# One gather of an expert's two rows in a retrieval layer, with the work beside it cut to pair size

## Chip, cores and metric

One Trainium2 chip, one of its cores. The metric is the device time of one execution in microseconds (us). Engines are called PE (TensorE), DVE (VectorE), ACT (ScalarE), POOL (GpSimd) and SP (SyncE).

## What is computed

A layer of a diffusion backbone works on 256 latent rows of 2048 channels. Its first half mixes tokens; the change leaves it alone. Its second half is a retrieval of single-neuron experts, then a gated residual and a layer norm:

```python
q = _normalize((hf @ p['peer_wq']).reshape(t, PEER_HEADS, PEER_DKEY))
s1 = einsum('thd,hkd->thk', q[..., :half], subkeys[:, 0])     # 8 heads, 128 keys
s2 = einsum('thd,hkd->thk', q[..., half:], subkeys[:, 1])
v1, i1 = top_k(s1, 16);  v2, i2 = top_k(s2, 16)
best_s, pos = top_k(v1[..., :, None] + v2[..., None, :], 16)  # of 256 sums
idx, gate = 128 * i1 + i2 at pos, softmax(best_s)             # 128 experts of a token
act = gelu(einsum('td,tkd->tk', h, p['peer_u'][idx]))
out = einsum('tk,tkd->td', act * gate, p['peer_v'][idx])
x   = layer_norm(alpha * x + gate2 * out)
```

`peer_u` and `peer_v` have 16384 rows of 2048 floats (8 KB). Each of 256 tokens reads 128 rows of each: 537 MB in all.

## The kernel before, in words

The retrieval stands in `block_ef` (from L1516). The tokens are two tiles of 128, the tokens of a tile on the 128 partitions. A **unit** is one tile and one head; there are 16 units, 0 to 7 for tile 0 and 8 to 15 for tile 1 (`PH` is 8). A unit has 16 chosen experts per token and is done in four **batches** (`h`) of four experts (`n`, `S` is 4). So there are 64 batches of four experts, 256 experts in all, and each expert is a different row of the tables on each partition.

For one batch, POOL gathers four U tiles into `u_slot` (in `u_rows`) and then four V tiles into `v_slot` (in `gates`), each by one indirect DMA of 128 rows of 8 KB (L1681 to L1689). A U gather waits until the dot product of the expert before in that slot is done (`u_free`), a V gather until PE is done with it (`v_free`); POOL works through this list in its order.

DVE's `batch` (L1938) waits for each U tile, forms its dot product with the token rows (`tensor_tensor_reduce`, L1943), copies the next batch's indices, and after the fourth waits for ACT's gelu of all four and multiplies by the gate (`co`, L1952). Then it does a third of the selection for the next unit: `rank_halves` (h 0), `rank_pairs` (h 1), `weigh` (h 2). ACT's `batch` (L1741) makes the gelu of the four dots and then four diagonal matrices (`dia`, L1754); there are eight of them, two sets by turns. PE's `batch` (L2127) multiplies each diagonal with its V tile into four PSUM banks: four matmuls of 512 columns for one expert, each seen as two records in the trace, summed over all experts of a tile.

Beside the batches run these: queries of later heads are projected in pieces of four matmuls on PE, one piece behind a batch, two at one place (`project_q`, L2082, places in `PIECES`, L1630), in units 0 to 3; DVE normalises groups of queries behind batch 1 of units 0, 2 and 4 (`normalise_queries`, L1851, called at L2033). In unit 7 PE spreads three rows (gate, norm scale and shift) over the partitions, one row of four matmuls behind each of the batches 0 to 2 (`spread_row`, L2134, called at L2189); from the second row on it waits at its start that ACT has copied the row before out of PSUM (`wide_a`). ACT makes that copy (L1794) behind all four diagonals of its batches 1, 2 and 3 of unit 7. In unit 8 DVE gates and finishes tile 0 behind batch 1 and batch 2 (`gate_ffn`, `finish`). The last batch of tile 1 is followed by `gate_last`, `finish` and the store.

## Time and profile before

| | us |
|---|---|
| median of 3 runs (3532.04 to 3535.64) | 3533.4 |
| the profiled execution | 3533.74 |
| its span, first to last instruction | 3532.0 |
| PE busy | 3271.1 |
| DVE busy | 1586.8 |
| POOL busy | 903.9 |
| ACT busy | 512.1 |

The first 2200 us are the token mixing, where PE is busy nearly all the time. The retrieval begins with the first gather at 2214 us and goes on to the end. A share of the DMA is the mean share of the core's 16 DMA engines; transfers overlap a little at their ends, so a full DMA reads 1.00 to 1.04. Times of a row are us from the start of the span.

### The profile page before, as it was taken

The page shows a single profiled execution, that of the slowest core. Times are in us where ns is not written, and L with a number is a line of the kernel's source. Part 1 is how long each engine was busy: PE and PEld are TensorE (multiplying, and loading weights), DVE is VectorE, ACT ScalarE, POOL GpSimd, SP SyncE. Part 2 cuts the span into 40 slices and gives each one's busy share as a digit, 9 for nine tenths or more (in the row PEclk, how much of TensorE's full clock was granted, in tenths as well). Part 3 has the DMA queues.
Part 4 walks back from the last instruction along what each step waited for, and adds up shares of the span by engine and source line. Part 5 has one row for each costly group of instructions (what it writes and reads, how often), then busy time and mean ns, then how long its engine had stood idle before and what let it go on. Part 6 is the DMA issues. An engine that isn't in the chain of part 4 may idle for free. (4 is left out here: it accounts for less than half of the span.)

```text
span 3532.0 us, 32337 instructions
## 1 busy us (share of the span) xinstructions
PE 3271.1 (93%) x11108; PEld 1984.7 (56%) x11108; DVE 1586.8 (45%) x2952; ACT 512.1 (14%) x1032; POOL 903.9 (26%) x612
## 2 busy tenths in 40 slices
PE   6999999999999999999999999898988888787887
PEld 2467667585857666788788854343433333333333
DVE  6544444344434444322100004656565667656564
ACT  2312212121212122101000001111111021101010
POOL 0011202020211112000000001455455555555553
PEclk9999999999999999999999999999998989888888
DMA  9754454545364544554544476999999999999997
GB/s 359 294 214 179 183 192 166 205 150 221 128 232 149 210 181 181 197 179 166 200 172 151 152 269 222 412 427 427 427 419 423 423 418 424 425 428 428 427 428 317
DMA packets 154087, 989.17 MB, mean 280 GB/s; under 512 B 17915, under 2 KB 30748, under 8 KB 46236
## 3 DMA queue, kind: packets, MB, share of 16 engines
q0 software_dynamic: 73728, 536.90, 36.1%
q1 hardware_dynamic: 69120, 424.88, 32.8%
q10 hardware_dynamic: 11168, 26.45, 1.9%
q8 instruction: 43, 0.70, 0.1%
q14 instruction: 28, 0.23, 0.0%
HBM read 969.06 MB, written 19.10 MB: 280 GB/s over the span
## 5 line engine op out<-in xcount | busy, mean ns | idle before, releaser
L2119 PE MATMUL ps<-gates,diagonal 128*128 128x512 f32 x2048 | 993.1, 647 | 204.4 <-ACT diagonal L1754 204.4
L1050 PE MATMUL ps<-mT,ring 128*128 128x256 f32 (+1 forms) x4096 | 1169.4, 446 | 1.1 <-PEq L217 1.1
L1050 PEld LDWEIGHTS ps<-mT,ring 128*128 128x128 f32 x4096 | 774.4, 190 | 389.6 <-issue 320.0
L2119 PEld LDWEIGHTS ps<-gates,diagonal 128*128 128x128 f32 x2048 | 420.7, 208 | 775.9 <-issue 636.5
L1943 DVE CUSTOM_DVE_ANT_0 u_rows<-u_rows,yhy 128x2048 f32<-128x2048 f32 x256 | 586.0, 2292 | 477.3 <-DMA u_rows<-in_peer_u_dram,expert_index 468.6
L1689 POOL DMA_INDIRECT gates<-in_peer_v_dram,expert_index x256 | 405.7, 1585 | 519.3 <-PE ps L2119 441.4
L1689 POOL DMA_INDIRECT u_rows<-in_peer_u_dram,expert_index x256 | 282.3, 1103 | 133.5 <-issue 129.9
L691 POOL TENSOR_TENSOR dd<-mask_f,dt_g 128x1024 f32<-128x1024 f32 x16 | 30.3, 1896 | 950.0 <-DVE dt_g L952 949.4
L1168 PE MATMUL ps<-mT,ring 128*128 128x256 f32 x1024 | 225.1, 380 | 0.7 <-PEq L639 0.7
L1501 PE MATMUL ps<-yss,ring 128*128 128x256 f32 x1024 | 223.6, 379 | 0.0
L1168 PEld LDWEIGHTS ps<-mT,ring 128*128 128x128 f32 x1024 | 193.2, 190 | 31.6 <-issue 6.3
L1501 PEld LDWEIGHTS ps<-yss,ring 128*128 128x128 f32 x1024 | 194.6, 190 | 26.5
L842 DVE SCALAR_TENSOR_TENSOR conv<-ps,tap_g,conv 128x510 f32<-128x510 f32 (+1 forms) x48 | 33.8, 704 | 346.8 <-ACT conv L706 346.8
L1748 ACT ACTIVATE gelu<-dot 128x4 f32<-128x4 f32 x64 | 13.1, 205 | 1068.4 <-DVE dot L1943 1068.4
L856 DVE SCALAR_TENSOR_TENSOR ada_sums<-ada_tiles,csil,ada_sums 128x1024 f32<-128x1024 f32 x120 | 154.0, 1283 | 4.0
L1480 DVE TENSOR_TENSOR t<-gates,ps 128x256 f32<-128x256 f32 x16 | 6.7, 422 | 311.7 <-PE ps L1501 311.7
L699 POOL TENSOR_TENSOR rows<-rows,cT 128x2048 f32<-128x2048 f32 x16 | 72.1, 4524 | 173.3 <-ACT rows L780 173.3
L1501 PE MATMUL ps<-yhy,ring 128*128 128x256 f32 x512 | 113.2, 379 | 0.0
L2093 PE MATMUL ps<-ring,mT 128*128 128x512 f32 x256 | 112.9, 594 | 0.0
L842 DVE SCALAR_TENSOR_TENSOR hyb<-ps,tap_g,hyb 128x255 f32<-128x255 f32 x48 | 23.1, 481 | 198.9 <-ACT hyb L706 198.9
L2068 PE MATMUL ps<-ring,mT 128*128 128x512 f32 x256 | 110.3, 592 | 1.8 <-PEq L1451 1.8
L706 ACT ACTIVATE conv<-ps,tap_g 128x512 f32<-128x512 f32 (+1 forms) x48 | 35.5, 741 | 518.4 <-PE ps L1050 517.3
(314 smaller groups left out, 2345.7 us busy)
## 6 DMA issues: line engine op xcount, KB each, us to landing
ring<-in_w_stream_dram SPq DMA_DIRECT2D x160, 1024.0 KB, 4.9
ada_tiles<-in_w_ada_dram SPq DMA_DIRECT2D x64, 1024.0 KB, 6.7
ring<-in_w_mix_dram SPq DMA_DIRECT2D x64, 768.0 KB, 4.1
ring<-in_w_mod_dram SPq DMA_DIRECT2D x32, 1024.0 KB, 11.6
ring<-in_w_out_dram SPq DMA_DIRECT2D x32, 1024.0 KB, 4.9
rows<-cum_rows_scratch SPq DMA_DIRECT2D x16, 1536.0 KB, 12.9
ring<-in_w_q_dram SPq DMA_DIRECT2D x16, 1024.0 KB, 8.3
hf_scratch<-hf ACTq DMA_DIRECT2D x8, 768.0 KB, 6.2
```

Source lines behind the costliest of these rows:

```text
L699: nc.gpsimd.tensor_tensor(rows[:, r, :, 0:T], rows[:, r, :, 0:T], cT[:].unsqueeze(1).to_broadcast([P, HPG, T]), ALU.mult).then_inc(ce, 1)
L706: nc.scalar.activation(dst, ps[:, k % 4, 0:n], ACT.Identity, bias=tap[:, ci, 3:4], scale=tap[:, ci, 1:2]).then_inc(mid, 1)
L842: nc.vector.scalar_tensor_tensor(view[:, :, 1:T], src[:, :, 0:T - 1], tap[:, ci, 0:1], view[:, :, 1:T], ALU.mult, ALU.add).then_inc(conv_v, 1)
L856: nc.vector.scalar_tensor_tensor(adas[:], adat[:, b, j, :], m.csil[:, k, 0:1], adas[:], ALU.mult, ALU.add).then_inc(ada_used, 1)
L1050: mm = nc.tensor.matmul(ps[:, k % 4, 0:n], m.ring[:, slot, kt * P:(kt + 1) * P], m.mT[:, kt, 0:n], start=(kt == 0), stop=(kt == KT - 1))
L1168: mm = nc.tensor.matmul(m.ps[:, k % 2, 0:T], m.ring[:, slot, kt * P:(kt + 1) * P], m.mT[:, kt, 0:T], start=(kt == 0), stop=(kt == KT - 1))
L1501: mm = nc.tensor.matmul(ps[:, 2 * b + (k >= HK), 0:T], m.ring[:, slot, kk * P:(kk + 1) * P], rhs, start=(k in (0, HK)), stop=(k in (HK - 1 ...
L1689: nc.gpsimd.indirect_dma_start(slots[n], None, table, bass.IndirectOffsetOnAxis(ap=idx[:, h % 2, n:n + 1], axis=0)).then_inc(into[n], 16)
L1943: nc.vector.tensor_tensor_reduce(out=u_slot[n], in0=u_slot[n], in1=h2[:, t, :], scale=1.0, scalar=0.0, op0=ALU.mult, op1=ALU.add, accum_ou ...
L2068: mm = nc.tensor.matmul(ps[:, 4 + n % 2, :], m.mT[:, k, t * P:(t + 1) * P], m.ring[:, slot, kk * CH:(kk + 1) * CH], start=(k == 0), stop=( ...
L2093: mm = nc.tensor.matmul(ps[:, 4 + t, :], m.mT[:, k, T + t * P:T + (t + 1) * P], m.ring[:, slot, kk * CH:(kk + 1) * CH], start=(k == 0), st ...
L2119: return nc.tensor.matmul(ps[:, 4 * t + b, :], dia[:, (h % 2) * S + n, :], v_slot[n][:, b * CH:(b + 1) * CH], start=first and n == 0, stop ...
```

## The change

U and V of an expert stand side by side in one table of 16384 rows of 16 KB, and one gather brings both. The 64 KB of slots per partition are four pair slots instead of four U and four V slots; a pair slot is given back by PE, behind the V product. Diagonals are four instead of eight. What was done once for a batch is done once for a pair: gelu, coefficient and diagonal. The selection is cut into parts behind the pairs. A query piece is cut into four quarters, one behind each pair; a row's spreading is cut the same way. Gating and finishing of tile 0 go into four chunks each behind the pairs of batches 2 and 3 of unit 8. The last batch gathers U and V apart again, by turns, from the same table seen as 8 KB halves. The diff, cut to its core:

```diff
-                with pool.Fori(0, UNITS) as u:
+                def gather(n, into, table, rows, done):
+                    pool.sem_inc(turns, 1)
+                    nc.gpsimd.indirect_dma_start(
+                        into, None, table, bass.IndirectOffsetOnAxis(ap=rows[:, n:n + 1], axis=0)).then_inc(done[n], 16)
+                def batch(u, h):
+                    pool.wait_ge(idx_v, NB * u + (h + 1))
+                    for n in range(S):
+                        pool.wait_ge(pair_free, TOPK * u + (S * h + n + 1))
+                        gather(n, pair[n], d.peer, idx[:, h % 2, :], pair_in)
...
+                pool.wait_ge(idx_v, NB * UNITS + 1)
+                halves = d.peer.rearrange("e (a n) -> (e a) n", a=2)
+                for n in range(S):
+                    pool.wait_ge(pair_free, TOPK * UNITS - S + n + 1)
+                    gather(n, u_half[n], halves, idx2[:, 0, :], pair_in)
+                    gather(n, v_half[n], halves, idx2[:, 1, :], last_in)
...
                 def batch(u, h, ...):                                  # ACT
-                    act.wait_ge(u_free, TOPK * u + (S * h + 2 * S))
-                    nc.scalar.activation(gel[:], dot[:], ACT.Gelu_apprx_tanh).then_inc(gel_a, 1)
-                    act.wait_ge(co_v, NB * u + (h + 1))
                     for n in range(S):
-                        if not first:
-                            act.wait_ge(v_free, TOPK * u + (S * h + n + 1 - S))
-                        nc.scalar.activation(dia[:, (h % 2) * S + n, :], m.ident[:], ACT.Copy, scale=co[:, n:n + 1]).then_inc(dia_a, 1)
+                        act.wait_ge(dot_v, TOPK * u + (S * h + n + 1))
+                        nc.scalar.activation(gel[:, n:n + 1], dot[:, n:n + 1], ACT.Gelu_apprx_tanh).then_inc(gel_a, 1)
+                        act.wait_ge(co_v, TOPK * u + (S * h + n + 1))
+                        act.wait_ge(pair_free, TOPK * u + (S * h + n + 1))
+                        nc.scalar.activation(dia[:, n, :], m.ident[:], ACT.Copy, scale=co[:, n:n + 1]).then_inc(dia_a, 1)
...
                 def batch(u, t, h, last=False, beside=None):           # DVE
                     for n in range(S):
-                        v.wait_ge(u_in[n], 16 * step + 16)
+                        v.wait_ge(pair_in[n], 16 * step + 16)
                         nc.vector.tensor_tensor_reduce(...)
-                    v.wait_ge(gel_a, step + 1)
-                    v.wait_ge(dia_a, S * step)
-                    nc.vector.tensor_tensor(co[:], gel[:], gate[:, span(TOPK * u + S * h, S)], ALU.mult).then_inc(co_v, 1)
+                        v.wait_ge(gel_a, S * step + (n + 1))
+                        v.wait_ge(dia_a, S * step + (n + 1 - S))
+                        nc.vector.tensor_tensor(co[:, n:n + 1], gel[:, n:n + 1], gate[:, span(TOPK * u + (S * h + n), 1)], ALU.mult).then_inc(co_v, 1)
+                        if h == 0 and n < 3:
+                            rank_halves(u + 1, n)
+                        elif h == 1:
+                            rank_pairs(u + 1, n)
+                        elif h == 2 and n == 2:
+                            weigh(u + 1)
+                        if beside is not None:
+                            beside(n)
...
+                    batch(PH, 1, h, beside={2: gate_first, 3: finish_first}.get(h))
...
                 def batch(u, t, h, ..., pieces=(), spread=None):       # PE
                     for n in range(S):
                         await_row(u, h, n)
                         for b in range(4):
                             mm = row_product(u, t, h, n, b, first, last)
-                        mm.then_inc(v_free, 1)
+                        mm.then_inc(pair_free, 1)
+                        for piece in pieces:
+                            project_q(*piece, quarters=range(n, n + 1))
+                        if spread is not None:
+                            spread_row(spread, n)
-                def spread_row(n):
-                    if n == 0:
+                def spread_row(n, b):
+                    if n == 0 and b == 0:
                         pe.wait_ge(rows2_in, 48)
                         pe.wait_ge(sc_a, len(PAIRS))
-                    else:
+                    elif b == 0:
                         pe.wait_ge(wide_a, n)
-                    for b in range(4):
-                        mm = nc.tensor.matmul(ps[:, 4 + b, :], m.ones[0:1, :], m.ring[0:1, n, b * CH:(b + 1) * CH], start=True, stop=True)
-                    mm.then_inc(wide_pe, 1)
+                    mm = nc.tensor.matmul(ps[:, 4 + b, :], m.ones[0:1, :], m.ring[0:1, n, b * CH:(b + 1) * CH], start=True, stop=True)
+                    if b == 3:
+                        mm.then_inc(wide_pe, 1)
...
                 for u in range(SPLIT, PH):
                     for h in range(NB):
-                        batch(u, 0, h, last=(u == PH - 1 and h == NB - 1))
-                        if u == PH - 1 and h < 3:
-                            spread_row(h)
+                        batch(u, 0, h, last=(u == PH - 1 and h == NB - 1), spread=h if u == PH - 1 and h < 3 else None)
```

ACT's copies of the spread rows and DVE's `normalise_queries` stand where they stood. The table is put together outside the kernel.

## Rows read from the trace of the kernel before

**Rows 1.** The page's slices: DMA share in tenths, and what it moved
```profile
DMA  9754454545364544554544476999999999999997
GB/s 359 294 214 179 183 192 166 205 150 221 128 232 149 210 181 181 197 179 166 200 172 151 152 269 222 412 427 427 427 419 423 423 418 424 425 428 428 427 428 317
```

**Rows 2.** DMA view, 3100 to 3400: packets; queue, packets, MB, share
```profile
DMA packets 17606, 128.21 MB, mean 427 GB/s; under 512 B 1956, under 2 KB 1956, under 8 KB 1956
...
q0 software_dynamic: 17606, 128.21, 101.1%
```

**Rows 3.** Timeline of one batch: start, us, engine, line, operation [idle, releaser]
```profile
3098.57 2.29 DVE L1943 CUSTOM_DVE_ANT_0 u_rows<-u_rows,yhy 128x2048 f32<-128x2048 f32 x1 [8.66 <-DMA u_rows<-in_peer_u_dram,expert_index]
...
3105.92 2.29 DVE L1943 CUSTOM_DVE_ANT_0 u_rows<-u_rows,yhy 128x2048 f32<-128x2048 f32 x1 [0.15 <-DMA u_rows<-in_peer_u_dram,expert_index]
...
3108.68 0.16 DVE L1952 TENSOR_TENSOR coefficient<-gelu,expert_gate 128x4 f32<-128x4 f32 x1 [0.46 <-ACT gelu L1748]
3108.96 1.28 ACT L1754 ACTIVATE diagonal<-ident,coefficient 128x128 f32<-128x128 f32 x4 [0.49 <-DVE coefficient L1952]
...
3109.49 16.76 PE L2119 MATMUL ps<-gates,diagonal 128*128 128x512 f32 x32 [3.93 <-ACT diagonal L1754]
...
3118.20 2.29 DVE L1943 CUSTOM_DVE_ANT_0 u_rows<-u_rows,yhy 128x2048 f32<-128x2048 f32 x1 [9.35 <-DMA u_rows<-in_peer_u_dram,expert_index]
```

**Rows 4.** Timeline: a batch's row products, the V gathers they release
```profile
3089.87 15.69 PE L2119 MATMUL ps<-gates,diagonal 128*128 128x512 f32 x32 [3.93 <-ACT diagonal L1754]
...
3099.50 2.17 POOL L1689 DMA_INDIRECT gates<-in_peer_v_dram,expert_index  x1 [2.50 <-PE ps L2119]
3102.94 1.19 POOL L1689 DMA_INDIRECT gates<-in_peer_v_dram,expert_index  x1 [1.26 <-PE ps L2119]
3106.37 2.66 POOL L1689 DMA_INDIRECT gates<-in_peer_v_dram,expert_index  x1 [2.24 <-PE ps L2119]
```

**Rows 5.** DMA view, 3507.89 to 3507.91: the last 4-byte packet alone
```profile
q0 software_dynamic: 1, 0.00, 2.8%
```

**Rows 6.** DMA view of 26.77 to 30.3, where all packets have 16 KB
```profile
q1 hardware_dynamic: 95, 1.56, 103.5%
```

**Rows 7.** The tile `gates`: V gathers, from issue to landing
```profile
DMA to landing us min/median/max: 5.9/12.5/16.8
```

**Rows 8.** Start: POOL's timeline; the other queue, 2200 to 2300
```profile
2248.90 0.94 POOL L1689 DMA_INDIRECT gates<-in_peer_v_dram,expert_index  x1 [10.85 <-PE ps L2119]
...
q1 hardware_dynamic: 1152, 8.39, 21.6%
```

**Rows 9.** The end: PE's last products, DVE's first gating
```profile
3501.74 16.90 PE L2119 MATMUL ps<-gates,diagonal 128*128 128x512 f32 x32 [3.21 <-ACT diagonal L1754]
...
3513.53 0.69 DVE L1987 TENSOR_TENSOR ring<-ring,ps 128x512 f32<-128x512 f32 x1 [12.28 <-PE ps L2119]
```

**Rows 10.** Unit 7: ACT's copies (line view), PE's spreading (timeline)
```profile
L1794 ACT COPY ring<-ps x3: 1842/1865/1865, 2829.8 to 2871.9; 128x2048 f32<-128x2048 f32 x3
...
2846.04 4.46 PE L2142 MATMUL ps<-ring,ones 1*128 1x512 f32 x8
```

**Rows 11.** PE's timeline, query stage: products behind idle time
```profile
2265.16 15.68 PE L2119 MATMUL ps<-gates,diagonal 128*128 128x512 f32 x32 [6.77 <-ACT diagonal L1754]
...
2287.32 14.00 PE L2119 MATMUL ps<-gates,diagonal 128*128 128x512 f32 x32 [2.61 <-ACT diagonal L1754]
```

**Rows 12.** Stretch, us; PE, PEld, DVE, ACT, POOL busy; clock, DMA share, GB/s
```profile
3071.00:3073.00 2.00, 2.00 (x4) 0.83 (x3) 1.85 (x13) 1.70 (x3) 1.39 (x3) 0.50 1.03 434
```

**Rows 13.** DVE's timeline, units 0 and 2: last `rank_pairs` part, next dot
```profile
2268.81 0.76 DVE L1919 TENSOR_TENSOR mT<-mT,best_index_f 128x256 f32<-128x256 f32 x2
...
2277.39 2.29 DVE L1943 CUSTOM_DVE_ANT_0 u_rows<-u_rows,yhy 128x2048 f32<-128x2048 f32 x1
...
2435.60 0.76 DVE L1919 TENSOR_TENSOR mT<-mT,best_index_f 128x256 f32<-128x256 f32 x2
...
2442.77 2.27 DVE L1943 CUSTOM_DVE_ANT_0 u_rows<-u_rows,yhy 128x2048 f32<-128x2048 f32 x1
```

More of the change, by code:

```diff
@@ L1739, in exps, with batch @@
                     nc.scalar.activation(ex[:], arg[:], ACT.Exp).then_inc(ex_a, 1)
-                def batch(u, h, first=False, last=False):
+                def batch(u, h, last=False, root_0=False):
                     if h == 2 and not last:
@@ L1773, in _ @@
                     for h in range(NB):
-                        batch(u, h, u == 0 and h == 0)
+                        batch(u, h)
                         if u in GROUPS_AT:
@@ new lines, in rank_halves @@
+                def rank_halves(unit, part):
+                    if part == 0:
+                        n = cs.inc(nc.vector.tensor_copy(scan, scores[:, span(2 * unit, 2), :]))
+                        after(n, 0)
+                        for a in range(2):
+                            cs.inc(nc.vector.max(best[:, a, 0:8], scan[:, a, :]))
+                    elif part == 1:
+                        after(cs.now(), 1)
+                        for a in range(2):
+                            cs.inc(nc.vector.max_index(bidx[:, a, 0:8], best[:, a, 0:8], scan[:, a, :]))
+                            cs.inc(nc.vector.match_replace(scan2[:, a, :], best[:, a, 0:8], scan[:, a, :], -3.0e38))
+                    else:
+                        after(cs.now(), 2)
+                        for a in range(2):
+                            n = cs.inc(nc.vector.max(best[:, a, 8:16], scan2[:, a, :]))
+                        after(n, 3)
+                        for a in range(2):
+                            cs.inc(nc.vector.max_index(bidx[:, a, 8:16], best[:, a, 8:16], scan2[:, a, :]))
@@ new lines, in batch @@
+                        v.wait_ge(pair_in[n], 16 * step + 16)
+                        nc.vector.tensor_tensor_reduce(out=u_half[n], in0=u_half[n], in1=h2[:, t, :], scale=1.0, scalar=0.0,
+                                                       op0=ALU.mult, op1=ALU.add, accum_out=dot[:, n:n + 1]).then_inc(dot_v, 1)
+                        if n == 0 and last and h == NB - 2:
+                            for a in range(2):
+                                nc.vector.tensor_scalar(idx2[:, a, :], eidx[:, UNITS * TOPK - S:], 2.0, float(a), ALU.mult, ALU.add).then_inc(idx_v, 1)
+                        elif n == 0 and not (last and h == NB - 1):
+                            nc.vector.tensor_copy(idx[:, 1 - h % 2, :], eidx[:, span(TOPK * u + (S * h + S), S)]).then_inc(idx_v, 1)
@@ L1969, in modulate_rows @@
                     v.wait_ge(h2_p, 5)
[L1970 to L1980 removed]
+                    nc.vector.memset(idle[:, 8:9], 0.0).then_inc(pair_free, S // 2)
                 def gate_last():
@@ L2019, in _ @@
                 v.wait_ge(sc_a, 1)
-                rank_halves(0)
-                rank_pairs(0)
-                v.wait_ge(u_free, S)
+                for n in range(3):
+                    rank_halves(0, n)
+                for n in range(4):
+                    rank_pairs(0, n)
                 nc.vector.tensor_copy(idx[:, 0, :], eidx[:, 0:S]).then_inc(idx_v, 1)
@@ L2080, in turn_h2, with project_q @@
                         mm.then_inc(h2_pe, 1)
-                def project_q(c, kq, t):
-                    if kq == 0:
+                def project_q(c, kq, t, quarters=range(4)):
+                    if kq == 0 and 0 in quarters:
                         if c == 0:
@@ L2090, in project_q @@
                     slot = await_tile(pe, m, START_Q, 4 * c + kq)
-                    for kk in range(4):
+                    for kk in quarters:
                         k = 4 * kq + kk
@@ L2176, in _ @@
                     for h in range(NB):
-                        batch(u, 0, h, first=(u == 0 and h == 0))
+                        batch(u, 0, h, first=(u == 0 and h == 0), pieces=PIECES.get((u, h), ()))
                         done, new = turns_at(u, h)
```

208 lines of the change are left out of this document (98 added, 110 removed).

## The prediction, as it stood before the result

> **What bounds the kernel now.** I read the slices of the page first: from the slice in which the retrieval starts the DMA engines are at nine tenths or more in every slice up to the last, at 412 to 428 GB/s [rows 1]. The DMA view of 300 us in the middle says the same more sharply: share 101.1%, 128.21 MB, 427 GB/s [rows 2]. Then one batch in the timeline: DVE's first dot products of two batches start 19.63 us apart, each released by a gather's landing [rows 3]. A batch moves 8 gathers, so one gather of 1 MiB takes 2.45 us of the DMA. DVE, ACT, POOL and PE all wait within the batch; PE's products take 15.69 to 16.76 of the 19.63 us [rows 3, 4]. So the retrieval runs at the pace of the transfers, and nothing that makes an engine faster there can help. The change can win in two ways only: fewer us per byte, or less time at the two ends. It loses wherever the queue of gathers runs dry, which it now hardly does.
>
> **The packets.** The 8 KB packets: 1.011 x 16 engines x 300 us are 4853 us; less 1956 small ones of 9 ns (2.8% of 16 x 20 ns, rows 5) this is 4835 us for 15650, so 309.0 ns each [rows 2, 5]. A load with 16 KB packets, 95 of them: 1.035 x 16 x 3.53 / 95 = 615 ns [rows 6]. Two short ones less a long one is 3 ns, and one completion packet of 9 ns goes with each pair. A pair has 8 rows on an engine: 8 x 3 + 9 = 33 ns, times 256 pairs = 8 us saved. The ends: nothing, if the gather cuts a row in two; 9 ns for each packet that falls away, as if all of a 4-byte packet's time were fixed, 9 x 9 x 256 = 21 us. I take **-8**, nearest to the row of 16 KB packets, which is a plain load; the trace of before has no gather of such rows. A pair's transfer is then about 4.9 us.
>
> **The way round of a pair slot.** This is the new thing to price. Before, a U slot came free behind its dot product, 2.3 us after landing. Now both halves come free behind the V product. From landing: dot to the start of PE's product 3.57 us (3105.92 to 3109.49) [rows 3]; the product of one expert 3.43, the distance of the V gathers that PE releases; PE's end (3089.87 + 15.69) to POOL's start at 3106.37 is 0.81 [rows 4]; POOL's start to the first byte between 0.94, the shortest descriptor writing [rows 8], and 3.45, the shortest landing 5.9 [rows 7] less 2.45 of transfer. I take 2.5, between the two. Sum 10.3 us. Three other slots give the DMA 3 x 4.9 = 14.7 us of work meanwhile, so the plain batch has 4.4 us to spare and stays at the transfers' pace. Chunks of gating (three operations of 0.69 us for one pair [rows 9]) raise DVE's 2.9 us of a pair (dot to coefficient, rows 3) to 5.0, a few tenths over 4.9 for eight pairs; the 4.4 us hide it. If that cover were gone they would cost 1 to 2 us. The parts of the selection and the query quarters (0.9 us of PE, a fourth of 3.43) are hidden by the same cover. So are 192 more gelus, since ACT is busy a seventh of the span. These edits count 0.
>
> **A wait moved forward: the spread rows in unit 7.** This is the costliest line. PE's `spread_row` waits at its first matmul for `wide_a`, ACT's copy of the row before. ACT makes that copy behind all four diagonals of its own batch h. Before, PE asked for it behind all four products of batch h, when those diagonals were long made. Now PE asks behind the *first* pair of batch h, while the copy needs the dot products of pairs 1, 2 and 3, which have not landed. Queued behind PE's wait are the products of these three pairs; they hold three slots, and POOL, which goes by order, waits for the first of them. Count from the landing of pair 0: pair 3 lands at 14.7; its diagonal is ready 3.4 us later (3105.92 to 3108.96, and a fourth of 1.28) [rows 3], at 18.1; the copy takes 1.87 [rows 10], 20.0; the first matmul of the spread row a fourth of 4.46 [rows 10], 21.1; pair 1's product 3.43, 24.5. PE has then idled 12 us. Behind idle times of 4 to 7 us a batch's products took 15.7 to 16.8 us, behind 2.6 us they took 14.0 [rows 3, 4, 11], and the granted clock in such a start is 0.50, the 1.2 GHz level [rows 12]: I add 2.2 for the restart, 26.7. POOL 0.8 and the way to the first byte 2.5: 30.0. The DMA had pair 0's refill and ran dry at 4 x 4.9 = 19.6. So it stands 10.4 us; without the restart and with 0.94, 6.7; with 2.8 and 3.45, 11.9. It happens for row 1 and for row 2, each time from a slot cycle that has recovered: **+21** (13 to 24). Row 0 waits for no copy, and after batch 3 the copy comes behind the diagonals again, as before.
>
> **The query groups.** `normalise_queries` is still done in one go. From the start of the last part of `rank_pairs` to the next dot DVE needs 8.6 us in unit 0 and 7.2 in unit 2 [rows 13]; unit 4 has four query tiles like unit 2 and I give it the same. With the 2.9 from dot to coefficient of the pair before it, the next dot comes 11.5 and 10.1 us after the last one, instead of 4.9: late by 6.6 and 5.2. Before, eight slots hid this. Now 4.4 us are hidden; PE stands meanwhile, and I add the restart of 2.2. That gives 4.4 + 3.0 + 3.0 = **+10** (0 to 15: no restart and a spare of 6 us leave almost nothing).
>
> **The start.** PE finishes the earlier query pieces before its first product, and the first slot comes back only at 2248.9 [rows 8]. Before, U slots had been refilled by then. Eight megabytes of pairs and part of 8.39 MB of query weights [rows 8] fill most of these 35 us at 420 GB/s: I take **+1** (0 to 3).
>
> **The end.** The last U tile lands 2.45 us ahead of the last V tile, so its product may start 1.1 us after the last landing, cold. Before, the last landing was at 3507.9 [rows 5] and PE, started cold at 3501.74, had the first bank ready at 3513.5 [rows 9], 5.6 us later. With four records for a bank at half clock (3.4 us) the first bank would be ready at about 4.9. I take **0** (-1 to +2).
>
> **The sum** is made against the profiled execution: 3533.7 - 8 + 21 + 10 + 1 + 0 = 3557.7, or 24 us more. It is 0.3 us above the median of 3533.4, so the median would be about 3557.5. About 0.2%, 7 us, is what a measurement here can tell from no change.
>
> **The rivals.** *Longer packets pay, the waits are hidden* (faster). If the fixed part of a packet is all of 9 ns, the transfers give back 21 us, and if PE's wait for the copy and DVE's groups stay within the cover, nothing is lost: 3533.7 - 21 + 1 = 3514. It decides where the dry time of the queue stays below what the packets save. For it: the DMA is the bound in every row. Against: 615 ns for 16 KB, and three landings between PE's wait and the copy.
>
> *The change costs as much as it brings.* If only one of the two copy waits shows, or the way round is shorter than I think so that the query groups are covered: 3533.7 - 8 + 10 + 1 = 3537, within 0.2%.
>
> *The way round is too long in every batch* (much slower). With PE at half clock in each pair the product takes 6.9 instead of 3.43 and the way round 13.7 of 14.7; any DVE part or descriptor writing beside a dot (2.66 instead of 0.94 us, rows 4 and 8) then exceeds it. It decides at 14.7 us. At 0.5 to 1 us for each of 64 batches this is 32 to 64 us more, about 3600. Against it: PE's pauses would be 1.5 us, and a batch behind a pause of 2.6 us took 14.0 us [rows 11], as at full clock. The Trainium skill, "TensorE: Matmul & The Clock Gate", section "HAM oscillation — how this bites in real kernels", tells of kernels whose waits between bursts of matmuls put the clock back to half for every tile; by that rule this rival would be the outcome, and the trace bears it out for pauses of 4 us, not for short ones.
>
> *A row of 16 KB is cut in two.* Then the 8 us are not won: 3566, within the forecast's own range.
>
> **How the numbers follow.** Forecast 0.66 (3540 to 3580: the ends of the terms, -8 to 0 of packets, 13 to 24, 4 to 15, 0 to 3, -1 to 2), faster rival 0.09, no change 0.15, much slower 0.10. The range leaves out the first and the last of these rivals: 3526 to 3580. Slower by over 0.2%: 0.66 + 0.10 = 0.76; within: 0.15; faster: 0.09.
>
> **What would show it.** In the DMA's slices of the changed kernel two gaps of some 10 us in unit 7, behind the first spread matmuls, with PE waiting for ACT's copy; shorter dips behind batch 1 of units 0, 2 and 4; elsewhere a full DMA with batches some 0.1 us shorter. The packet count of the gathers falls from 73728 to about half if a row is one packet. I am wrong if unit 7 shows no gap, or if plain batches take longer than 19.6 us.

## The result, and the profile after

The changed kernel takes 3574.4 us (median; 3572.0 to 3577.3), the kernel before 3533.2 (3532.0 to 3535.6) beside it: a ratio of 1.0115, 95% interval 1.0103 to 1.0128, or 41 us slower. The forecast was 3557.5, 24 us slower. The profiled execution after the change took 3577.3 us with a span of 3575.6, so between the two profiled executions there are 43.6 us.

The page of the kernel after, its slices and the queue of the gathers, to be held against [rows 1]; each slice is 89 us:

```profile
DMA  9754554535354454544644486999999979999997
GB/s 356 300 200 180 179 198 172 209 138 226 136 221 176 181 189 171 208 164 159 229 150 150 155 311 243 386 431 405 430 399 430 392 315 413 431 431 431 425 431 316
...
q0 software_dynamic: 37440, 536.89, 35.4%
```

Where nothing disturbs it, the retrieval is faster than before (431 GB/s in a slice, against 412 to 428). But four slices stand out: 405 and 399 GB/s, which hold the query groups of units 2 and 4, and 392 and 315, which hold unit 7. (The group of unit 0 lies in the slice with 386, where the retrieval starts.) The queue of the gathers has 37440 packets instead of 73728 for the same bytes: a row of 16 KB is one packet.

The DMA view of 3100 to 3400 us, the stretch of [rows 2], in the kernel after:

```profile
DMA packets 8848, 128.72 MB, mean 429 GB/s; under 512 B 992, under 2 KB 992, under 8 KB 992
...
q0 software_dynamic: 8848, 128.72, 100.4%
```

128.72 MB against 128.21. Pair for pair it is clearer. Each of the 16 DMA engines ends its part of a gather with a small completion packet; taking the middle one of the 16 as the landing, the landings are 4.8625 us apart in the median, against twice 2.453 before. That is 43.5 ns for each of 252 pairs, 11.0 us in all. A 16 KB packet takes 611 ns, an 8 KB packet 309.

Now the first gap, in the timeline of the kernel after (start, duration, engine, line; in brackets the idle time before it and what ended it). Line 2184 is the spread row, 2156 a pair's product, 1807 ACT's copy of the row before, 1765 a diagonal, 1685 a gather's issue, 1960 a dot product:

```profile
2837.37 2.29 DVE L1960 CUSTOM_DVE_ANT_0 u_rows<-u_rows,yhy 128x2048 f32<-128x2048 f32 x1 [1.99 <-DMA u_rows<-in_peer_dram,expert_index]
...
2840.76 3.70 PE L2156 MATMUL ps<-u_rows,diagonal 128*128 128x512 f32 x8
...
2845.28 0.94 POOL L1685 DMA_INDIRECT u_rows<-in_peer_dram,expert_index  x1 [3.73 <-PE ps L2156]
...
2854.80 0.40 ACT L1765 ACTIVATE diagonal<-ident,coefficient 128x128 f32<-128x128 f32 x1 [0.35 <-DVE coefficient L1972]
2855.11 1.85 ACT L1807 COPY ring<-ps 128x2048 f32<-128x2048 f32 x1
2856.79 2.29 DVE L1960 CUSTOM_DVE_ANT_0 u_rows<-u_rows,yhy 128x2048 f32<-128x2048 f32 x1 [0.27 <-DMA u_rows<-in_peer_dram,expert_index]
...
2857.00 2.07 PE L2184 MATMUL ps<-ring,ones 1*128 1x512 f32 x2 [12.54 <-ACT ring L1807]
2859.00 5.99 PE L2156 MATMUL ps<-u_rows,diagonal 128*128 128x512 f32 x8
...
2864.92 1.12 PE L2184 MATMUL ps<-ring,ones 1*128 1x512 f32 x2
2865.80 0.94 POOL L1685 DMA_INDIRECT u_rows<-in_peer_dram,expert_index  x1 [19.59 <-PE ps L2156]
2865.97 3.70 PE L2156 MATMUL ps<-gates,diagonal 128*128 128x512 f32 x8
...
2873.71 2.29 DVE L1960 CUSTOM_DVE_ANT_0 u_rows<-u_rows,yhy 128x2048 f32<-128x2048 f32 x1 [13.35 <-DMA u_rows<-in_peer_dram,expert_index]
```

PE stands for 12.54 us until ACT's copy has ended, then needs 2.07 and 5.99 us for what takes 1.12 and 3.70 a few us later. POOL, which needs that product for the next slot, has no gather to issue for 19.59 us. DVE's next row lands 13.35 us late. The same happens again 35 us on (12.72 us of PE, 5.68 for the product). Two landing intervals are 18.30 and 18.80 us instead of 4.86: 27.4 us.

The same stretch by windows (from:to, length, PE busy, granted clock, DMA share, GB/s):

```profile
2836.00:2844.00 8.00, 7.91 (x18) 1.00 1.01 432
2844.00:2856.00 12.00, 0.47 (x2) 0.61 0.89 382
2856.00:2864.00 8.00, 7.00 (x9) 0.52 0.00 0
2864.00:2872.00 8.00, 8.00 (x18) 1.00 0.59 221
```

For these 8 us no byte moves, and PE works off what holds the slots at 0.52 of its clock, the 1.2 GHz level but for a moment. Windows cut at the last completion packet of the last gather and at the first packet of the next show the whole of the dry time, and what stands at its two ends:

```profile
2854.60:2856.50 1.90, 0.00 (x0) 0.50 0.08 30
2856.50:2867.45 10.95, 10.45 (x16) 0.67 0.00 0
2867.45:2868.85 1.40, 1.40 (x5) 1.00 1.12 304
```

No gather packet moves for 11.0 us, and none for 10.8 at the second wait. The landings are late by more than that, 13.4 and 13.9 us: the middle engine had done its part of the last gather 1.7 and 2.3 us before the last one had (the share of 0.08 is the stragglers'), and it began the next 0.8 us after the first one.

The other loss, the query group of unit 0, in the timeline after; lines 1867 to 1877 are the normalisation (compare [rows 13]):

```profile
2274.87 2.29 DVE L1960 CUSTOM_DVE_ANT_0 gates<-gates,yhy 128x2048 f32<-128x2048 f32 x1 [0.32 <-DMA gates<-in_peer_dram,expert_index]
...
2279.23 2.06 DVE L1867 BATCH_NORM_STATS2 q_stats<-mT 128x6 f32<-128x256 f32 x6
...
2284.15 2.03 DVE L1877 TENSOR_SCALAR mT<-mT,q_mv,q_rstd 128x256 f32<-128x256 f32 x6
...
2286.09 2.28 DVE L1960 CUSTOM_DVE_ANT_0 u_rows<-u_rows,yhy 128x2048 f32<-128x2048 f32 x1
...
2289.30 5.82 PE L2156 MATMUL ps<-u_rows,diagonal 128*128 128x512 f32 x8 [3.71 <-ACT diagonal L1765]
...
2295.94 1.84 POOL L1685 DMA_INDIRECT u_rows<-in_peer_dram,expert_index  x1 [12.40 <-PE ps L2156]
...
2304.79 2.29 DVE L1960 CUSTOM_DVE_ANT_0 u_rows<-u_rows,yhy 128x2048 f32<-128x2048 f32 x1 [7.39 <-DMA u_rows<-in_peer_dram,expert_index]
```

From one dot product to the next 11.2 us pass; the product behind it runs cold, that is in part at the lower clock (5.82 us), and a landing comes 6.9 us late. Units 2 and 4 lose 5.0 and 6.7 in the same way: 18.6 us together.

The account: -11.0 + 27.4 + 18.6 = 35 of 43.6 us. The first packet of the gathers moves 1.5 us later, ahead of any wait for a slot (in kernels 5 and 6 below, with the same gathers, it is 3.3 and 0.1 us), and the tail is 0.3 us longer. The remaining 7 us lie in ten single intervals of 5.2 to 7.4 us in units 7 to 9 and 13, less 5.6 us in such intervals before. Two of them stand behind gathers whose issue took 3.03 and 2.24 us in place of 0.94 (at 2811.47 and 3385.07 us); I did not follow them all.

### The profile page after: what moved, and what is told of

Read it like the earlier page. It is cut to its first block and busy times, and to the rows that moved or that the text cites. A ratio compares the mean times of both kernels' runs of the same rounds, so it can differ in the third digit from the quotient of the medians.

```text
span 3575.6 us, 32604 instructions
## 1 busy us (share of the span) xinstructions
PE 3246.5 (91%) x11108; PEld 1944.7 (54%) x11108; DVE 1616.9 (45%) x3154; ACT 571.2 (16%) x1224; POOL 493.3 (14%) x360
## 3 DMA queue, kind: packets, MB, share of 16 engines
q0 software_dynamic: 37440, 536.89, 35.4%
q1 hardware_dynamic: 69120, 424.88, 32.5%
## 5 line engine op out<-in xcount | busy, mean ns | idle before, releaser
L2156 PE MATMUL ps<-gates,diagonal 128*128 128x512 f32 x1024 | 481.6, 615 | 128.5 <-ACT diagonal L1765 128.3
L2156 PE MATMUL ps<-u_rows,diagonal 128*128 128x512 f32 x1024 | 486.6, 620 | 113.5 <-ACT diagonal L1765 113.4
L2156 PEld LDWEIGHTS ps<-gates,diagonal 128*128 128x128 f32 x1024 | 188.7, 193 | 419.5 <-ACT diagonal L1765 221.0
L2156 PEld LDWEIGHTS ps<-u_rows,diagonal 128*128 128x128 f32 x1024 | 191.4, 195 | 401.2 <-issue 253.0
L1960 DVE CUSTOM_DVE_ANT_0 u_rows<-u_rows,yhy 128x2048 f32<-128x2048 f32 x128 | 293.3, 2292 | 247.3 <-DMA u_rows<-in_peer_dram,expert_index 245.3
L1960 DVE CUSTOM_DVE_ANT_0 gates<-gates,yhy 128x2048 f32<-128x2048 f32 x128 | 293.4, 2292 | 188.7 <-DMA gates<-in_peer_dram,expert_index 183.8
L1685 POOL DMA_INDIRECT u_rows<-in_peer_dram,expert_index x126 | 132.7, 1053 | 604.3 <-PE ps L2156 531.5
L1501 PEld LDWEIGHTS ps<-yss,ring 128*128 128x128 f32 x1024 | 194.6, 190 | 26.4
L1685 POOL DMA_INDIRECT gates<-in_peer_dram,expert_index x126 | 132.6, 1052 | 488.9 <-PE ps L2156 331.5
L691 POOL TENSOR_TENSOR dd<-mask_f,dt_g 128x1024 f32<-128x1024 f32 x16 | 30.3, 1896 | 950.0 <-DVE dt_g L952 949.3
L2128 PE MATMUL ps<-ring,mT 128*128 128x512 f32 x256 | 119.8, 594 | 0.0
L1765 ACT ACTIVATE diagonal<-ident,coefficient 128x128 f32<-128x128 f32 x256 | 102.7, 401 | 81.0 <-DVE coefficient L1972 81.0
```

The lines of the kernel that those rows point to most:

```text
L1501: mm = nc.tensor.matmul(ps[:, 2 * b + (k >= HK), 0:T], m.ring[:, slot, kk * P:(kk + 1) * P], rhs, start=(k in (0, HK)), stop=(k in (HK - 1 ...
L1685: nc.gpsimd.indirect_dma_start(into, None, table, bass.IndirectOffsetOnAxis(ap=rows[:, n:n + 1], axis=0)).then_inc(done[n], 16)
L1765: nc.scalar.activation(dia[:, n, :], m.ident[:], ACT.Copy, scale=co[:, n:n + 1]).then_inc(dia_a, 1)
L1960: nc.vector.tensor_tensor_reduce(out=u_half[n], in0=u_half[n], in1=h2[:, t, :], scale=1.0, scalar=0.0, op0=ALU.mult, op1=ALU.add, accum_ou ...
L2128: mm = nc.tensor.matmul(ps[:, 4 + t, :], m.mT[:, k, T + t * P:T + (t + 1) * P], m.ring[:, slot, kk * CH:(kk + 1) * CH], start=(k == 0), st ...
L2156: return nc.tensor.matmul(ps[:, 4 * t + b, :], dia[:, n, :], v_half[n][:, b * CH:(b + 1) * CH], start=first and n == 0, stop=last and n == ...
```

## The experiments

Base of the first five is the kernel after; later ones build on these. Ratios are to the kernel before, run beside each. It took 3533.2 us beside the changed kernel and 3534.3 to 3535.2 beside the experiments, so a difference between two kernels of different rounds is uncertain by some 2 us on top of the intervals of their ratios.

**1. The rows spread behind the batch again.**

```diff
-    batch(u, 0, h, ..., spread=h if u == PH - 1 and h < 3 else None)
+    batch(u, 0, h, ...)
+    if u == PH - 1 and h < 3:
+        for b in range(4):
+            spread_row(h, b)
```

> The changed kernel with one part undone: PE spreads each of the three rows whole behind all four products of its batch in unit 7, as before the change, and no longer in quarters behind the pairs. Theory (PE waits for ACT's copy with three landed pairs behind it, and the queue runs dry twice): the two landing intervals of 18.30 and 18.80 us go back to about 4.86, which gives back 13.4 + 13.9 = 27 us; the whole row of 4.5 us of PE may cost some tenths of a us to 1 us three times. 3574.4 - 27 + 0 to 3 = 3547 to 3550. Rival (the pair slots come back too late in general, and unit 7 only collects what is late already): the gaps move to the next batches, 3560 or more.

Measured: 3548.0 us (1.0036, 1.0025 to 1.0047), 26.4 us less than the changed kernel; expected 24 to 27. The longest interval in unit 7 is now 7.7 us. The copy wait of two lines of PE is the larger part of the loss, and it is gone without moving elsewhere.

**2. The quarters one pair later.**

```diff
-                        if spread is not None:
-                            spread_row(spread, n)
+                        if spread is not None and n >= 1:
+                            for b in ((), (0,), (1,), (2, 3))[n]:
+                                spread_row(spread, b)
```

> The changed kernel, with the quarters of the spread rows moved one pair later: the first quarter, with its wait for ACT's copy, behind the second pair of its batch, the next behind the third, the last two behind the fourth. Theory (the wait ends with the copy, whenever it begins, and what runs dry is the number of landed pairs that stand behind it): one pair fewer stands behind it, so each of the two gaps is a landing interval of 4.86 us shorter: 3574.4 - 9.7 = 3565; the two long landing intervals are about 13.4 and 13.9 us. Rival (what costs is that PE cools and restarts, not how many pairs stand behind it): no difference, 3574, as PE still waits long enough to cool.

Measured: 3561.6 us (1.0072, 1.0057 to 1.0088), 12.8 less; expected 9.7. The two long intervals are 14.31 and 11.84. In its timeline:

```profile
2855.11 2.07 PE L2185 MATMUL ps<-ring,ones 1*128 1x512 f32 x2 [7.70 <-ACT ring L1807]
2857.10 6.62 PE L2156 MATMUL ps<-gates,diagonal 128*128 128x512 f32 x8
...
2864.54 0.94 POOL L1685 DMA_INDIRECT gates<-in_peer_dram,expert_index  x1 [15.39 <-PE ps L2156]
```

PE's first wait shrinks by 4.84 us, one landing interval, from 12.54 to 7.70, while the cold restart stays (6.62). The second shrinks by more, from 12.72 to 5.79. So the price goes with the number of landed pairs behind the wait, as the theory had it; the rival (no difference) falls.

**3. PE kept busy in the two waits.**

```diff
                     elif b == 0:
+                        pe.wait_ge(zero_v, 1)
+                        for k in range(13):
+                            nc.tensor.matmul(ps[:, k % 4, :], zero[:], h2[:, 0, 0:CH], start=False, stop=False)
                         pe.wait_ge(wide_a, n)
```

> The changed kernel, with work added in PE's two long waits of unit 7: ahead of each wait for ACT's copy 13 matmuls of 512 columns with a weight tile of zeros, which add nothing to the sums (13 x 0.86 = 11.2 of the 12.5 us). The wait ends when it did, but PE comes out of it at full clock. Theory (after the copy the spread matmul and the product, 2.07 + 5.99 us instead of 1.1 + 3.5, run at half clock, and the slot comes free that much later): each gap is 3.4 us shorter, 3574.4 - 6.8 = 3567.6. Rival (the clock has recovered before it matters, or the gap is set by the copy and the way of the refill alone): no difference, 3574.

Measured: 3568.1 us (1.0093, 1.0078 to 1.0109), 6.3 less; expected 6.8. The intervals of the two ratios overlap, so the time alone shows little; the trace shows more. Its timeline and windows at the first wait, line 2188 being the matmuls with zeros:

```profile
2844.73 11.32 PE L2188 MATMUL ps<-yhy,zero 128*128 128x512 f32 x26
2854.15 1.85 ACT L1809 COPY ring<-ps 128x2048 f32<-128x2048 f32 x1
2856.05 1.12 PE L2190 MATMUL ps<-ring,ones 1*128 1x512 f32 x2
2857.10 3.70 PE L2159 MATMUL ps<-u_rows,diagonal 128*128 128x512 f32 x8
```

```profile
2852.00:2860.00 8.00, 8.00 (x19) 1.00 0.29 122
```

The spread matmul and the product are back at 1.12 and 3.70 us and the clock at 1.00, with the copy still what ends the wait. The time in which no gather packet moves is 7.8 us instead of 11.0: of the first gap 3.2 us are the restart, as 2.07 + 5.99 against 1.12 + 3.70 says, and the rest is the wait. At the second wait it worked only in part. PE stood for 0.93 us between the last zeros and the copy's end, the clock fell behind that all the same (0.53 from 2890 to 2892 us), and the product took 5.40; why, no run shows. That gap is shorter by only 1.6 us. That the total still comes near the 6.8 expected is therefore partly luck.

**4. The queries' normalisation in three parts.** The moments, the inverse root and the scaling stand behind the first three pairs of batch 2, ACT's root behind its first pair, PE's first turn behind its third product.

```diff
-                        batch(u, 0, h)
-                        if h == 1 and u in GROUPS_AT:
-                            normalise_queries(GROUPS_AT[u])
+                        group = GROUPS_AT.get(u) if h == 2 else None
+                        batch(u, 0, h, beside=group and (lambda n: query_part(group, n)))
```

> The changed kernel, with the queries' normalisation cut into three parts behind the first three pairs of batch 2 of units 0, 2 and 4 (moments; inverse root; scaling), ACT's root behind the first pair of that batch and PE's first turn behind its third product. Theory (one block of 7 to 9 us on DVE between two dot products outlasts the spare time of a slot): the intervals of 11.8, 9.1 and 5.6, and 11.6 us go back to 4.86, which gives back 6.9 + 5.0 + 6.7 = 18.6 us: 3556. Rival (it is PE's turns and scores that hold the slots, not DVE): the long intervals stay with their batch, 3570 or more.

Measured: 3558.3 us (1.0065, 1.0048 to 1.0082), 16.2 less; expected 18.6. In unit 0 of its timeline the dot products now come 4.5 and 5.3 us after one another:

```profile
2285.05 2.28 DVE L1978 CUSTOM_DVE_ANT_0 u_rows<-u_rows,yhy 128x2048 f32<-128x2048 f32 x1
...
2289.51 2.29 DVE L1978 CUSTOM_DVE_ANT_0 gates<-gates,yhy 128x2048 f32<-128x2048 f32 x1
...
2292.83 2.03 DVE L1878 TENSOR_SCALAR mT<-mT,q_mv,q_rstd 128x256 f32<-128x256 f32 x6
2294.77 2.28 DVE L1978 CUSTOM_DVE_ANT_0 gates<-gates,yhy 128x2048 f32<-128x2048 f32 x1
```

The long intervals of units 0, 2 and 4 are gone. PE's first turn moved with the block; its other turns and its scores, still in place, cost nothing that shows. With the 11.2 us between dot products above, it was one uncut block on DVE.

**5. Both.** The edits of 1 and 4 together.

> Both edits together: rows spread behind the batch, queries in three parts. Theory: the two losses lie in different units and add up: 3574.4 - 27 - 18.6 + 0 to 3 = 3529 to 3532, which is 0 to 5 us faster than the kernel before, as the longer packets alone bring 11 us and the start and small gaps take some of it. Rival (the gaps share a cause, so that mending one mends part of the other): between 3535 and 3550.

Measured: 3533.3 us (0.9996, 0.9986 to 1.0005), 41.1 less; the single edits add up to 42.6. Two separate losses, then, and no third of their size. But it is level with the kernel before, a little short of the 3529 to 3532 expected. What is left in unit 7 stands in its timeline:

```profile
2825.25 4.50 PE L2203 MATMUL ps<-ring,ones 1*128 1x512 f32 x8
...
2829.68 9.68 PE L2173 MATMUL ps<-u_rows,diagonal 128*128 128x512 f32 x16
```

A whole row takes PE 4.50 us between two products, and landings behind two such rows come 3.9 and 1.5 us late (8.78 and 6.34 us after the one before; the expectation of 6 counts these as dry stretches of 2.9 and 0.75 us).

**6. The rows in quarters, but a batch early.** With the queries in parts (4), each row's first quarter comes a batch after the copy it needs.

```diff
-    batch(u, 0, h, ..., spread=h if u == PH - 1 and h < 3 else None)
+    batch(u, 0, h, ..., spread={(6, 2): 0, (7, 0): 1, (7, 2): 2}.get((u, h)))
...
-                    if h:
-                        act.wait_ge(wide_pe, h)
-                        nc.scalar.copy(m.ring[:, h - 1, :], ...)
+                        k = {(6, 3): 0, (7, 1): 1, (7, 3): 2}.get((u, h))
+                        if k is not None:
+                            act.wait_ge(wide_pe, k + 1)
+                            nc.scalar.copy(m.ring[:, k, :], ...)
```

> The queries in three parts, and the rows in quarters again, but each row a whole batch after the copy of the row before: row 0 behind the pairs of batch 2 of unit 6, row 1 in batch 0 and row 2 in batch 2 of unit 7, with ACT's copies behind its batch 3 of unit 6, batch 1 and batch 3 of unit 7. So no quarter waits for a copy, and no row of 4.5 us of PE stands between two products. Theory (it was not the quarters that cost, but the wait ahead of the first): the dry stretches of 2.9 and 0.75 us that the kernel with both edits still has in unit 7 go, 3533.3 - 3.6 = 3529.7, which is 5 us (0.14%) faster than before. Rival (quarters behind pairs hold the slots too long by themselves, as each makes the way round 1.1 us longer): 3533 or more.

Measured: 3529.5 us (0.9986, 0.9977 to 0.9995): the fastest of all, 5.7 us or 0.14% faster than before. Its slices:

```profile
DMA  9754554545363545544544476999999999999997
GB/s 360 294 215 178 183 193 165 208 150 221 128 232 141 219 173 184 197 177 172 196 170 152 151 270 230 387 431 431 429 428 427 420 430 428 429 431 432 420 429 308
```

From the first full slice to the last no slice is below 420 GB/s. So quarters behind pairs are good; what cost was only that the first of them asked for a copy that its own batch had yet to release.

**7. Two gathers of 8 KB rows into the same slots.** On kernel 5, and again on kernel 6.

```diff
-                        gather(n, pair[n], d.peer, idx[:, h % 2, :], pair_in)
+                        gather(n, u_half[n], d.peer_u, idx[:, h % 2, :], pair_in)
+                        gather(n, v_half[n], d.peer_v, idx[:, h % 2, :], last_in)
```

> The kernel with both edits, but each pair is fetched by two gathers of 8 KB rows (U from one table, V from another) into the two halves of the same four pair slots, so that the packets are those of before and the slots those of the change. Theory (a 16 KB packet of 611 ns stands against two of 309 ns, and one completion packet falls away: 43.5 ns for a pair): 252 x 43.5 ns = 11 us slower than with both edits, about 3541. Rival (all of a packet's fixed part is saved, as in the faster rival of the prediction): 21 us slower. Second rival (the landing interval of a pair does not hang on the packet's length): no difference.

> The kernel with the queries in three parts and the rows in quarters a batch early, but each pair fetched by two gathers of 8 KB rows into the same four pair slots. It repeats the test of the packets on a kernel whose queue is nowhere dry for more than 1.7 us. Theory (43.5 ns for a pair, 252 pairs, and no other difference): 11 us slower than with 16 KB rows, 3529.5 + 11 = 3540. Rival (only the 5 us that the same pair of kernels with rows spread behind the batch showed): 3535.

Measured: 3538.4 us (1.0009, 0.9999 to 1.0018) on kernel 5, 5.1 us slower than with 16 KB rows; 3538.0 (1.0010, 1.0001 to 1.0019) on kernel 6, where the ratios differ by 0.0024, 8.5 us. The DMA view of 3100 to 3300 us, first of kernel 6 and then of the same with 8 KB rows:

```profile
DMA packets 5922, 86.26 MB, mean 431 GB/s; under 512 B 657, under 2 KB 657, under 8 KB 657
```

```profile
DMA packets 11741, 85.50 MB, mean 427 GB/s; under 512 B 1305, under 2 KB 1305, under 8 KB 1305
```

The pace is 0.9% better with long rows, and 0.9% of the 1256 us that the gathers take at 8 KB is the expected 11 us. Of these the two comparisons find 5 and 8.5 (each uncertain by 4 to 5): between the theory and its rival. The rest fits the dry times, most of which lie at the start, where the first slots come back. From the first packet to the last no gather packet moves for 6.5 us in all in kernel 5 and for 1.9 in its 8 KB form, for 4.6 in kernel 6 and for 2.0 in its 8 KB form. The 11.0 us less these differences of 4.6 and 2.6 are 6.4 and 8.4. That U, landing 2.45 us ahead of V, gives the dot product a start that 16 KB rows don't give may be the reason; no run separates it.

**8. How much spare a slot's way round has.** Two ways to lengthen it, in four runs. The first, on kernel 5, in ACT:

```diff
                         act.wait_ge(dot_v, TOPK * u + (S * h + n + 1))
+                        for k in range(2):
+                            nc.scalar.copy(scratch[:, k, :], h2[:, 0, :])
```

> The kernel with both edits (rows spread behind the batch, queries in three parts), with work added that only delays: ahead of each pair's gelu ACT makes two copies of 2048 columns into a scratch, some 1.9 us each, so the way round of each pair slot is 3.8 us longer. Theory from the traces after the change (in plain batches a refill waits about 4.85 us from POOL's start to its first byte, and 1.75 where the queue is dry, so the spare is 3.1 us): each way round is 0.7 us too long, and 61 batches make 43 us, about 3576. Rival (the spare of the prediction, 4.4 us): the plain batches hide it, only the few places that are already short get longer, 3533 to 3545.

Measured: 4086.0 us (1.156), 553 us slower than kernel 5, by neither account. The timeline says why:

```profile
3100.30 2.29 DVE L1981 CUSTOM_DVE_ANT_0 u_rows<-u_rows,yhy 128x2048 f32<-128x2048 f32 x1
...
3106.68 0.16 DVE L1993 TENSOR_TENSOR coefficient<-gelu,expert_gate 128x1 f32<-128x1 f32 x1 [4.07 <-ACT gelu L1765]
3106.76 2.29 DVE L1981 CUSTOM_DVE_ANT_0 gates<-gates,yhy 128x2048 f32<-128x2048 f32 x1
```

DVE waits for ACT's gelu between two dot products, so the delay adds to DVE's own work of a pair: 6.46 us from dot to dot even without the selection's parts, against 4.86 of transfer. The experiment made another bound instead of measuring the spare. On kernel 6 I then put the delay into POOL, ahead of each gather, in three sizes (the largest with a copy of 512 columns on ACT):

```diff
                         pool.wait_ge(pair_free, TOPK * u + (S * h + n + 1))
+                        pool.sem_inc(turns, 1)
+                        nc.gpsimd.memset(scratch[:], 0.0).then_inc(lag, 1)
+                        pool.wait_ge(lag, TOPK * u + (S * h + n + 1))
```

> The kernel with the queries in three parts and the rows in quarters a batch early, with work added that only delays: ahead of each gather POOL sets 2400 columns of a scratch, an estimated 2.1 us, so that the way round of each pair slot is that much longer, while no engine has more than 4.9 us of work for a pair (POOL some 3.1). Theory (spare 2.6 to 3.3 us: a refill waits 4.4 to 5.0 us from POOL's start to its first byte in plain batches and 1.75 where the queue is dry) and rival (spare 4.4 us as predicted) both say: hidden, 3529 to 3540, the rest in the few places that are short already.

> The same with 3800 columns on POOL (an estimated 3.3 us) and a copy of 512 columns on ACT ahead of each gelu (an estimated 0.6 us): 3.9 us more for each way round, and POOL some 4.3, DVE and ACT some 3.5 us for a pair, so still no engine is the bound. Theory (spare 2.6 to 3.3 us): 0.6 to 1.3 us too long in each of 61 batches, 37 to 79 us more, 3566 to 3608. Rival (spare 4.4 us): hidden, 3529 to 3545.

> The kernel with the queries in three parts and the rows in quarters a batch early, and POOL setting only 700 columns of a scratch ahead of each gather: by the two larger doses (2.1 us for 2400 columns, 3.28 for 3800, and 0.81 us until POOL sees its own semaphore) 0.69 + 0.81 = 1.5 us more for each way round. In the two larger doses the batches grew by 2.3 and 4.1 us for 2.9 and 4.7 us of delay, so the part that was hidden was only 0.6 us in both, while in the undelayed kernel a refill waits 2.6 to 3.3 us in the queue. Theory (the spare is those 2.6 us or more, and is lost only once the queue has run dry, since then PE cools to 1.2 GHz in the pauses and POOL's descriptor writing falls beside DVE's dot products): 1.5 us is hidden, 3529 to 3545. Rival (the spare is 0.6 us from the start): 0.9 us too long in each of 64 batches, 58 us more, 3587.

Measured: 3676.7 us (1.0401) with 2400 columns, 3794.6 (1.0735) with 3800, 3541.7 (1.0018, 1.0003 to 1.0033) with 700. For 2400 and 3800 columns both accounts fall: 2.1 us on paper was 2.9, as POOL sees its own semaphore 0.81 us late, and then cost 2.3 us a batch. Two views of the kernel with 2400 columns, the timeline of POOL, and of DVE:

```profile
3097.09 2.11 POOL L1696 MEMSET scratch<- 128x2400 bf16 x1
3100.01 2.37 POOL L1688 DMA_INDIRECT u_rows<-in_peer_dram,expert_index  x1 [0.81 <-POOL scratch L1696]
```

```profile
3097.35 1.88 DVE L1975 TENSOR_SCALAR expert_gate<-softmax_exp,softmax_sum 128x16 f32 x1
3099.26 2.29 DVE L1983 CUSTOM_DVE_ANT_0 gates<-gates,yhy 128x2048 f32<-128x2048 f32 x1
```

The windows of 3100 to 3300 us, first of that kernel, then of the one with 700 columns:

```profile
3100.00:3300.00 200.00, 147.49 (x288) 0.91 0.94 376
```

```profile
3100.00:3300.00 200.00, 151.88 (x329) 1.00 1.01 431
```

With 700 columns, 1.5 us are hidden in the plain batches (share 1.01, clock 1.00), and the 12 us by which it is slower than kernel 6 lie nearly all in units 0 to 9, where queries, rows and gating stand beside the pairs; the rival of 3587 falls. With 2.9 us the queue runs dry, and then three things come in that the full queue did not have: PE pauses for longer and falls to the lower clock at times (0.91 in the mean), POOL's issue falls beside a dot product and takes 2.37 us instead of 0.94, and DVE's small operations stand behind POOL's memset (1.88 us; 0.23 without). The last is the experiment's own doing, so the two larger doses measure no clean spare. That it lies between 1.5 and 2.9 us, with more lost than the excess once it is passed, is what they support; the share of each of the three I did not separate.

## Why the prediction was right, and where its sizes were off

**What bounds the kernel** held: outside the disturbed places the DMA share after is 1.00 to 1.01, and every gain and loss is a change of the gathers' pace or a dry queue.

**The packets**: -8 was predicted, -11.0 is the difference of the landing intervals, and 5 to 8.5 what the paired kernels show in the end. The long packet, put at 615 ns from a plain load, takes 611, so two short ones less a long one are 7 ns and not 3. One row is one packet, so the rival of a cut row falls; so does the one with all 21 us.

**The wait moved forward** was the costliest line, as predicted, in the two places predicted, with PE idle for 12.5 and 12.7 us (12 predicted, though its own stages, 7.0 to 20.0, make 13) and a copy of 1.85 (1.87). The time in which nothing moves was right as well: 11.0 and 10.8 us, 10.4 predicted. Two errors cancel in that: the restart was put at 2.2 from batches that had cooled for part of a batch and is 3.2 and 2.9, and the way from POOL's start to the first byte, put at 2.5, is 1.65. But 21 for the term was too small: the landings come 27.4 us late, and undoing it gave 26.4.

**The query groups** were the largest mis-sized term: 10 predicted, 18.6 in the intervals, 16.2 by cutting the block. The block was right (11.2 us between dot products in unit 0, 11.5 predicted), and so was its restart (5.82 against 3.70 for the product, 2.1; 2.2 predicted). No gather packet moves for 4.6, 1.8 and 4.3 us in the three groups, 10.7 together against the 10.4 of the prediction, where unit 2 is 1.2 us below its part and unit 4 1.3 above: that the sum fits so well is luck. Here too the landings come later than that.

**The way round**, "10.3 of 14.7, 4.4 to spare", is the step behind both misses. Its stages were right: in the timeline of unit 7 the product starts 3.4 us after its dot product (3.57 predicted) and POOL issues 4.5 us later (4.24 predicted), and the shortest time from POOL's start to the first byte, in dry moments, is 1.65 (1.75 in the expectations of 8). It counts from the last engine's landing to the first engine's first byte, and so gives the time in which all 16 stand.

What it left out is that a gather is done on 16 DMA engines that end it at different times: from the first to the last 1.2 to 2.3 us in the kernel after (medians of units), up to 3.1 in kernel 6. The slot counts as landed at the last one, while the engines that are ahead run dry first. In the five places the middle engine had ended 1.4 to 2.3 us before the last and began again 0.8 to 0.9 us after the first, and each place lost 2.3 to 3.2 us more than its dry time: 46.0 us of late landings for 32.5 us in which nothing moved. In plain batches of the kernel after a refill waits 4.6 us for its first byte, so 3.0 are spare and not 4.4; in kernel 6 it waits 3.8, so 2.1.

**The end** (0) held: 0.3 us. **The start** (+1) was about slots that come back late: from the first packet to the landing of the fifth pair the kernel after takes 0.7 us (last engine) to 2.0 us (middle engine) longer than the kernel before to its tenth gather, which fits. The 1.5 us by which its first packet is late are none of this.

**The rivals.** That the change costs as much as it brings would have needed one of the two copy waits to be hidden; both show. Its 3537 needs the query groups covered as well; either alone makes about 3547 by the prediction's own terms. The rival of a way round that is too long in every batch did not happen: plain pairs are 4.86 us apart, and the clock there is 1.00. It was nearer than its argument said, though, 1.5 to 2.9 us of delay away. With 2400 columns on POOL the clock fell behind most of PE's pauses of 1.9 to 4.3 us in the stretch of 3100 to 3300 us and behind none of those of 1.1 to 1.6 (0.91 in the mean; 0.89 with 3800 columns), and PE's pauses of 1.1 us in kernel 6 left it at 1.00. The rival's rule, from the Trainium skill, "TensorE: Matmul & The Clock Gate", section "HAM oscillation — how this bites in real kernels", is that waits between bursts of matmuls put the clock back each time. These runs bear it out for most of the longer waits and not for the short ones of a plain batch; the second wait of experiment 3, where it fell behind 0.93 us, fits neither.

So the direction and the mechanisms stood. The profiled time lay 19.6 us above the sum: 6.4 from the copy wait and 8.6 from the query groups (13.5 of these 15.0 are the 16 engines' different ends and starts in five places), 7 from small intervals that the sum did not have, 0.8 from the first packet and the end, less 3.0 of packets. Rounded, the parts make 19.8.

## What to carry to other kernels

When work is cut into pieces and moved between the steps of a pipeline, look at what the first piece waits for: if that is released by a step of the same round, everything that has landed stands behind it, and the price is the steps between wait and release. Larger transfers into fewer slots pay the rate and cost the cover. So list every uncut block of every engine, add the cold restart behind it, and hold the two against the new spare, from which the spread with which a transfer's engines end and begin is taken off first. Measure the spare before trusting it, with a delay that adds to no engine's own round.

## What the hardware showed that I had not expected

- The 16 DMA engines end one gather some 1 to 3 us apart, and this spread changes from stretch to stretch and between kernels. A dry queue costs each engine its own dry time, here 2.3 to 3.2 us more than the time in which all stand.
- PE's 13 matmuls with zeros, 11 us of useless work in each of two waits, took 3.2 and 1.6 us off the two gaps. In the second wait the clock fell behind 0.93 us without work, while plain batches with a pause of 1.1 us in every pair kept it at 1.00.
- POOL's writing of a gather's descriptors, 0.94 us alone, took 2.37 when it started 0.75 us into a dot product of DVE, and ended 0.83 us after it; a DVE operation of 0.23 us took 1.88 beside POOL's memset. The Trainium skill, "SBUF — State Buffer", section "Who interferes with whom", tells that DVE and GpSimd share a port pair by an exclusive lock, and that a DVE instruction with two SBUF inputs stands against a GpSimd instruction that reads SBUF. The first number fits it, as a dot product has two SBUF inputs; that this lock is the cause, no run here separates.
- POOL starts only 0.81 us after the end of its own memset that it waits for, as long as after the end of a product of PE [rows 4].
